# Plain and gated MLPs of a transformer kernel: one wide product for both halves of the input

## The edit

The high and low halves of the input lie side by side in one tensor `a2`. In the changed units one product of 512 columns multiplies a high weight tile with both halves, and its two results land in the two halves of a PSUM bank; the low tiles follow, with 256 columns into the first half. The two bank halves are added afterwards: ScalarE copies the second half, VectorE adds the first. In the plain chunk ScalarE now also does the square and its rounding, and one of the ada steps of a chunk now stands between VectorE's sum and its `hl` subtraction. The first and the last chunk of each MLP keep the old form. A plain MLP's wide units all use banks 5 and 6; a gated one's gate units use 6 and 7, its up units 4 and 5.

```diff
-        ah = sb("ah", [P, CT, S], F32R)
-        al = sb("al", [P, CT, S], F32R)
+        a2 = sb("a2", [P, CT, 2, S], F32R)
...
+        ah, al = a2[:, :, 0], a2[:, :, 1]
...
+        p_low, p_full = wflat[:, 1024:1536], wflat[:, 1536:2048]
+        g_low, g_full, u_low, u_full = (st[:, 4096 + 512 * k:4608 + 512 * k] for k in range(4))
...
+        def by_c(a):
+            return a.rearrange("p (c n) -> p c n", c=2)
+
+        def both(b, half):
+            return ps[:, b:b + 2, half * S:half * S + S]
...
+            def gated_chunk(cs, k, gate_used, buf):
+
+                act.wait_ge(w_used, gate_used)
+                A.activation(by_c(g_low), both(6, 1), ACT.Copy).then_inc(g_copied, 1)
+                act.wait_ge(g_sum, k)
+                A.activation(hr, g_full, ACT.Silu).then_inc(gated, 1)
+                act.wait_ge(w_used, gate_used + 1)
+                A.activation(by_c(u_low), both(4, 1), ACT.Copy).then_inc(u_copied, 1)
+                act.wait_ge(h_sq, cs + 1)
+                A.activation(hh[:, buf].rearrange("p c n -> p (c n)"), hs, ACT.Copy).then_inc(h_hi, 1)
+
+            def plain_chunk(cs, k, used_units, buf):
+
+                act.wait_ge(w_used, used_units)
+                A.activation(by_c(p_low), both(5, 1), ACT.Copy).then_inc(p_copied_low, 1)
+                act.wait_ge(p_sum, k + 1)
+                act.wait_ge(h_sq, cs)
+                A.activation(hr, p_full, ACT.Relu).then_inc(gated, 1)
+                act.wait_ge(gated, cs + 1)
+                act.wait_ge(h_hi, cs)
+                act.wait_ge(h_ready, cs)
+                A.activation(hs, hr, ACT.Square).then_inc(h_sq, 1)
+                act.wait_ge(h_sq, cs + 1)
+                A.activation(hh[:, buf].rearrange("p c n -> p (c n)"), hs, ACT.Copy).then_inc(h_hi, 1)
+
             def mlp(n0, c0):
+                k0 = 0 if n0 == U_MLP0 else CH1 - 2
+
                 def body(i):
                     for j in range(MLP_BODY):
-                        chunk(i * MLP_BODY + (c0 + j), up_end(n0, i, j, 2, MLP_BODY), 4 + j, False, j)
+                        used = up_end(n0, i, j, 2, MLP_BODY)
+                        if isinstance(i, int) and j == 0:
+                            chunk(c0, used, 4, False, 0)
+                        else:
+                            plain_chunk(i * MLP_BODY + (c0 + j), i * MLP_BODY + (k0 + j - 1), used, j)
...
+            def gated_chunk(cs, k, buf):
+
+                dve.wait_ge(g_copied, k)
+                V.tensor_tensor(by_c(g_full), both(6, 0), by_c(g_low), ALU.add).then_inc(g_sum, 1)
+                dve.wait_ge(u_copied, k)
+                V.tensor_tensor(by_c(u_full), both(4, 0), by_c(u_low), ALU.add).then_inc(u_sum, 1)
+                dve.wait_ge(u_sum, k)
+                dve.wait_ge(gated, cs + 1)
+                dve.wait_ge(h_ready, cs)
+                V.tensor_tensor(hs, hr, u_full, ALU.mult).then_inc(h_sq, 1)
+                dve.wait_ge(h_sq, cs + 1)
+                dve.wait_ge(h_hi, cs + 1)
+                V.tensor_tensor(flat(hl[:, buf]), hs, flat(hh[:, buf]).bitcast(F32), ALU.subtract).then_inc(h_ready, 1)
+
             def mlp(n0, c0, b0, nb):
+                k0 = 0 if n0 == U_MLP0 else CH1 - 2
+
                 def body(i, with_ada=True):
                     k = 0
                     for j in range(MLP_BODY):
-                        chunk(i * MLP_BODY + (c0 + j), 4 + j, False, j)
+                        cs = i * MLP_BODY + (c0 + j)
+                        wide = not (isinstance(i, int) and i == 0 and j == 0)
+                        if wide:
+                            kw = i * MLP_BODY + (k0 + j)
+                            dve.wait_ge(p_copied_low, kw)
+                            V.tensor_tensor(by_c(p_full), both(5, 0), by_c(p_low), ALU.add).then_inc(p_sum, 1)
+                        else:
+                            chunk(cs, 4, False, j)
+                        if with_ada:
+                            ada_add(i + b0, k)
+                            k += 1
+                        if wide:
+                            dve.wait_ge(h_sq, cs + 1)
+                            dve.wait_ge(h_hi, cs + 1)
+                            V.tensor_tensor(flat(hl[:, j]), hs, flat(hh[:, j]).bitcast(F32), ALU.subtract).then_inc(h_ready, 1)
                         for q in range(2):
                             u = n0 + 2 * j + 2 + q
                             split(u + 2 * MLP_BODY * i if isinstance(i, int) else (u, i), slot(u))
-                            for _ in range((2, 2, 1)[j] if q else (1, 1, 1)[j]):
-                                if with_ada:
-                                    ada_add(i + b0, k)
-                                    k += 1
+                            if with_ada and (q or j < 2):
+                                ada_add(i + b0, k)
+                                k += 1
...
+            def wide_unit(n, s, b):
+
+                unit_wait(n)
+                wh, wl = w_view(whi, s, CT, AW), w_view(wlo, s, CT, AW)
+                for m in range(AW // P):
+                    for c in range(CT):
+                        T.matmul(bank(b + m), wh[:, c, m * P:(m + 1) * P], a2[:, c].rearrange("p k n -> p (k n)"),
+                                 start=(c == 0), stop=False)
+                    for c in range(CT):
+                        ins = T.matmul(bank(b + m, S), wl[:, c, m * P:(m + 1) * P], ah[:, c], start=False,
+                                       stop=(c == CT - 1))
+                ins.then_inc(w_used, 1)
+
             def mlp(n0, c0, stage_name, b0, nb):
 
-                def up_(n, s, cs, b, name=None):
-                    if not isinstance(cs, int) or cs - c0 >= MLP_BODY:
-                        pe.wait_ge(gated, cs - (MLP_BODY - 1))
-                    a_unit(n, s, b, ah, al, name)
+                k0 = 0 if n0 == U_MLP0 else CH1 - 2
+
+                def up_(n, s, k, at_end):
+                    if at_end:
+                        pe.wait_ge(gated, c0 + 1)
+                        a_unit(n, s, 4, ah, al)
+                    else:
+                        if not isinstance(k, int) or k > 0:
+                            pe.wait_ge(p_sum, k)
+                        wide_unit(n, s, 5)
 
                 def body(i):
                     st_ = isinstance(i, int)
                     for j in range(MLP_BODY):
                         u = n0 + 1 + 2 * j + (2 * MLP_BODY * i if st_ else 0)
-                        up_(u if st_ else (u, i), slot(u), i * MLP_BODY + (c0 + j + 1), 4 + (j + 1) % MLP_BODY)
+                        up_(u if st_ else (u, i), slot(u), i * MLP_BODY + (k0 + j),
+                            st_ and i * MLP_BODY + j == CH1 - 2)
                         if n0 == U_MLP1 and st_ and i == nb and j == 0:
                             ada_cols()
                         if n0 == U_MLP1 and st_ and i * MLP_BODY + j == CH1 - 2:
@@ -2187,9 +2290,10 @@
 
                 entry_unit(n0, slot(n0), 4, ah, al, stage_name)
                 body(0)
-                with pe.Fori(1, nb) as i:
+                fixed = min(nb, (CH1 - 1) // MLP_BODY - 1)
+                with pe.Fori(1, fixed) as i:
                     body(i)
-                for i in range(nb, (CH1 - 1) // MLP_BODY):
+                for i in range(fixed, (CH1 - 1) // MLP_BODY):
                     body(i)
                 if n0 == U_MLP1:
                     return
@@ -2198,19 +2302,29 @@
 
             def swiglu(n0, c0, stage_name, gates):
 
-                def pair(u, i, cs, b, name=None):
-                    if not isinstance(cs, int) or cs - c0 >= FFN_BODY:
-                        pe.wait_ge(h_sq, cs - (FFN_BODY - 1))
-                    a_unit(u if i is None else (u, i), slot(u), b, ah, al, name)
-                    a_unit(u + 1 if i is None else (u + 1, i), slot(u + 1), b + 1, ah, al)
-
+                def pair(u, i, k):
+                    if not isinstance(k, int) or k > 0:
+                        pe.wait_ge(g_sum, k)
+                    wide_unit(u if i is None else (u, i), slot(u), 6)
+                    if isinstance(k, int) and k == k0:
+                        pe.wait_ge(h_sq, c0 + 1)
+                    if not isinstance(k, int) or k > 0:
+                        pe.wait_ge(u_sum, k)
+                    wide_unit(u + 1 if i is None else (u + 1, i), slot(u + 1), 4)
+
+                k0 = 0 if n0 == U_FFN1 else CH2 - 2
                 last = (CH2 - 1) // FFN_BODY - 1
 
                 def body(i):
                     st_ = isinstance(i, int)
                     for j in range(FFN_BODY):
                         u = n0 + 2 + 3 * j + (3 * FFN_BODY * i if st_ else 0)
-                        pair(u, None if st_ else i, i * FFN_BODY + (c0 + j + 1), 4 + 2 * ((j + 1) % FFN_BODY))
+                        if st_ and i == last and j == FFN_BODY - 1:
+                            pe.wait_ge(g_sum, k0 + CH2 - 2)
+                            a_unit(u, slot(u), 6, ah, al)
```

(48 more changed lines are left out.)

## The computation

```python
h = h + squared_relu_mlp(rms_norm(h, mlp_norm[layer]), w_up[layer], w_down[layer])   # relu(x @ w_up) ** 2 @ w_down, two layers
...
return (jax.nn.silu(h @ w_gate) * (h @ w_up)) @ w_down                               # swiglu, used twice
...
mod = c_act @ w_ada[l] + b_ada[l]                                                    # 1024 x 9216, for one row
```

## Where the time went without the edit

| | |
|---|---|
| time, median of 3 (lowest to highest) | 1212.42 us (1212.23 to 1212.66) |
| the profiled execution: time, span | 1212.66 us, 1211.0 us |
| TensorE busy, share of the span | 1180.5 us, 97% |
| VectorE busy | 838.8 us, 69% |
| ScalarE busy | 598.1 us, 49% |
| granted TensorE clock, mean | 0.998 |
| `hl` subtraction on VectorE (L1423), mean of one | 692 ns |
| 256-column products of `a_unit` (L1839 to L1841) | 1296 each |

### Profiler output for the unedited kernel

The page is one execution under the profiler, slowest core; times in us unless marked ns, Lnnn a source line. Parts: engine busy times, 40 slices in busy tenths (PEclk is TensorE's granted clock), DMA queues, the critical chain, the costliest instruction groups (busy, mean ns, idle before and its releaser), DMA issues.

```text
span 1211.0 us, 19661 instructions
## 1 busy us (share of the span) xinstructions
PE 1180.5 (97%) x7827; PEld 1072.5 (89%) x7827; DVE 838.8 (69%) x1127; ACT 598.1 (49%) x791; POOL 73.6 (6%) x111
## 2 busy tenths in 40 slices
PE   8999999999999999999999999999999999999997
PEld 8897899999889789999989999998988888999996
DVE  6676798888866669888576654457986866544545
ACT  5545544444545554444465334346756756434343
POOL 9200011110000001110000000000000000000000
PEclk9999999999999999999999999999999999999999
DMA  7633598997453259987635655544651053656560
GB/s 252 225 115 102 212 366 307 322 313 276 132 196 126 70 209 343 322 308 279 203 107 185 199 187 195 173 150 157 192 193 51 31 198 120 209 176 197 172 202 35
DMA packets 143241, 236.38 MB, mean 195 GB/s; under 512 B 6358, under 2 KB 106951, under 8 KB 143175
## 3 DMA queue, kind: packets, MB, share of 16 engines
q1 hardware_dynamic: 130402, 196.73, 48.8%
q0 software_dynamic: 10400, 37.77, 8.6%
q10 hardware_dynamic: 2372, 0.96, 0.3%
HBM read 234.37 MB, written 1.05 MB: 194 GB/s over the span
## 4 chain that ended last, share of the span: by engine, by line
PE 92%; DVE 4%; ACT 2%; issue 1%; POOL 0%; DVEq 0%; ACTq 0%; POOLq 0%
PE ps L1839 13%; PE ps L1841 13%; PE ps L1840 13%; PE ps L1949 10%; PE ps L1951 10%; PE ps L1953 10%; PE ps L1886 2%; PE ps L1888 2%; PE ps L1887 2%; PE ps L2038 1%; PE ps L2040 1%; PE ps L2039 1%; PE ps L2120 1%; PE ps L1973 1%; PE ps L1913 1%
## 5 line engine op out<-in xcount | busy, mean ns | idle before, releaser
L1065 DVE TENSOR_TENSOR wlo<-raw,whi 128x2048 fp32r<-128x2048 f32 (+2 forms) x185 | 417.3, 2260 | 194.3 <-ACT whi L610 193.9
L610 ACT ACTIVATE whi<-raw 128x2048 fp32r<-128x2048 f32 (+2 forms) x185 | 348.6, 1887 | 230.4 <-PE ps L1953 128.4
L1839 PE MATMUL ps<-ah,whi 128*128 128x256 f32 x1296 | 367.2, 283 | 3.3 <-DVE wlo L1538 1.4
L1840 PE MATMUL ps<-al,whi 128*128 128x256 f32 x1296 | 366.7, 283 | 0.0
L1841 PE MATMUL ps<-ah,wlo 128*128 128x256 f32 x1296 | 366.7, 283 | 0.0
L1839 PEld LDWEIGHTS ps<-ah,whi 128*128 128x128 f32 x1296 | 248.5, 192 | 6.2 <-DVE wlo L1538 1.7
L1840 PEld LDWEIGHTS ps<-al,whi 128*128 128x128 f32 x1296 | 248.6, 192 | 1.8
L1841 PEld LDWEIGHTS ps<-ah,wlo 128*128 128x128 f32 x1296 | 248.6, 192 | 0.0
L1949 PE MATMUL ps<-whi,hh 128*128 128x512 f32 x376 | 116.6, 391 | 0.0
L1951 PE MATMUL ps<-wlo,hh 128*128 128x512 f32 x376 | 116.1, 390 | 0.0
L1953 PE MATMUL ps<-whi,hl 128*128 128x512 f32 x376 | 116.0, 390 | 0.0
(11 more groups left out here) (415 smaller groups left out, 1788.6 us busy)
## 6 DMA issues: line engine op xcount, KB each, us to landing
stage<-in_w_ada_dram POOLq DMA_DIRECT2D x72, 512.0 KB, 6.7
raw<-in_w_up_dram SPq DMA_DIRECT2D x32, 1024.0 KB, 6.4
raw<-in_w_down_dram SPq DMA_DIRECT2D x32, 1024.0 KB, 7.5
raw<-in_ffn_w_gate_dram SPq DMA_DIRECT2D x22, 1024.0 KB, 5.3
raw<-in_ffn_w_up_dram SPq DMA_DIRECT2D x22, 1024.0 KB, 5.3
raw<-in_ffn_w_down_dram SPq DMA_DIRECT2D x22, 1024.0 KB, 5.0
raw<-in_moba_w_qkv_dram SPq DMA_DIRECT2D x11, 1024.0 KB, 7.4
raw<-in_w_in_dram SPq DMA_DIRECT2D x10, 1024.0 KB, 5.2
```

The costliest lines, as they stand in the source:

```text
L610: A.activation(whi[:, s, 0:size], raw[:, s, 0:size], ACT.Copy).then_inc(w_hi, 1)
L1065: V.tensor_tensor(wlo[:, s, 0:size], raw[:, s, 0:size], whi[:, s, 0:size].bitcast(F32), ALU.subtract).then_inc(w_lo, 1)
L1839: T.matmul(o, wmh, xh[:, c], start=(c == 0), stop=False)
L1840: T.matmul(o, wmh, xl[:, c], start=False, stop=False)
```

## Timing with the edit

The edit hardly moved the run time (-0.31%).

The changed kernel takes 1210.31 us (median) beside 1212.67 us for the kernel before, ratio 0.9969, 95% interval 0.9954 to 0.9984: faster by 2.4 us, outside the forecast range. The ratio compares means, and three of the 17 executions before took 1220.7 to 1222.3 us; without these it is 0.998, as for the medians. The profiled execution has a span of 1208.7 us (before 1211.0) at the same clock.

What follows compares the result with a forecast made beforehand. The prediction took TensorE to bound the kernel where the change acts. It summed 1212.4 - 12.3 (merged products) + 4 (TensorE waits in plain MLPs) to near 1204 us, and predicted 1203.5 us, range 1199 to 1209 us.

Steps and rivals of the forecast that it cites:

- What bounds the kernel outside the plain MLPs, and what a product costs: Mid-stage, where the change acts: TensorE bounds; products start 0.120 us apart at 256 columns, 0.228 us at 512.
- The size of TensorE's saving: In 64 changed plain and gated MLP units: 1,024 merged pairs save 0.012 us each, 12.3 us less.
- Gated copies and adds fit into idle time: In the gated MLPs, two added copies and two adds per chunk fit into idle time.
- The length of VectorE's loop in the plain MLPs: Three plain-MLP chunks: 28.8 us busy plus about 5.5 us waits, 34.3 us, against 33.1 us that TensorE needs.
- the rival for a slower kernel: Plain MLPs: waits twice as long, or ada traffic delaying weights; nine bodies lose about 1.7 us each, 1216 us; slower 0.04.
- The rings hide some 3 us of that in each plain MLP: Plain MLPs: rings hide some 3 us of VectorE's waits each; over nine loop bodies about 4 us return as TensorE waits.
- The sums: Whole kernel: 1212.4 - 12.3 + 4, near 1204 us; the stated prediction was 1203.5 us.
- The named rival for a slower kernel, DMA traffic: Plain MLPs: ada traffic, already at 323 GB/s and DMA share 0.95, delays the weights; ends at 1216 us; slower 0.04.

## Review

### Why the prediction was wrong

**What bounds the kernel outside the plain MLPs, and what a product costs: right.** The forecast took 0.120 us for a 256-column product and 0.228 us for one of 512, both as the distance between starts. In the plain MLPs of the changed kernel TensorE no longer set the pace, as told below. Eight wide products took 1.81 to 1.84 us there and eight narrow ones 0.96 us. The Trainium skill ("TensorE: Matmul & The Clock Gate", section "Back-to-back issue gap") gives a gap of N/2.4 + 2.5 ns for isolated products, 109 and 216 ns here, so by it two halves would cost only 2.5 ns more than one whole; for a stream with a weight load ahead of each product the same section gives about 131 ns at 512 columns. The traces, streams of that kind, agree with neither: 120 and 227 ns are the commonest gaps, 13 to 14 ns over N/2.4, and the measured gaps decide.

**The size of TensorE's saving: right mechanism, 1.2 us too large.** Forecast were 12.3 us for 1,024 merged pairs in 64 units. Where TensorE was not held up (all wide products kept, and VectorE squaring again in the plain chunks), the two plain MLPs became 2.50 and 2.51 us shorter and the gated ones 3.03 and 3.02 us, 11.1 us in all. A steady gated pair saved 0.37 us of the 0.38 forecast; the first pair of each gated MLP saved only 0.08 to 0.10 us (12.21 and 12.23 us before, 12.13 after), since there TensorE waits for low weights that came no sooner (two waits, 1.4 us, where it had been 0.9 us).

**Gated copies and adds fit into idle time: right.** The gated MLPs took 150.5 us each instead of 153.5 in every run with wide products there; with the plain MLPs put back to their old form, and only the gated ones changed, the kernel took 1206.5 us against 1212.6 us before.

**The length of VectorE's loop in the plain MLPs: right.** Forecast were 34.3 us for three chunks, 5.5 us of it waits for ScalarE, against TensorE's 33.1 us. Three down units of the changed kernel stood 11.32, 11.32 and 11.48 us apart, 34.1 us in all, and 33.1 us (3 x 11.03) once the loop was shortened. The waits in a chunk were mostly 0.91 us for ReLU, square and rounding and 1.04 us for the high-part copy behind them; from 140 to 300 us they sum to 27.6 us, 5.9 us for three chunks. They were not twice as long as forecast, as the rival for a slower kernel had it.

**"The rings hide some 3 us of that in each plain MLP": the step that failed.** The forecast set the weight buffers against VectorE's longer loop and let only about 4 us come back as TensorE waits. The buffers hid nothing. They can hide a deficit here only while VectorE has a lead, and it enters these MLPs without one. I took its position from the middle of the stage: in the kernel before, its first operation of a chunk starts at 203.63 us, 1.2 us after TensorE finished the unit at 202.44 us. At the entry it is another. The down unit starts when TensorE has ended the second up unit, and VectorE gets to that unit's result only later, first in the kernel before, then in the changed one:

```profile
146.28 0.68 PE L1949 MATMUL ps<-whi,hh 128*128 128x512 f32 x2
151.49 0.68 DVE L1420 TENSOR_TENSOR work<-work 128x512 f32<-128x512 f32 x1
```

```profile
146.25 0.70 PE L2032 MATMUL ps<-whi,hh 128*128 128x512 f32 x2
150.62 0.68 DVE L1499 TENSOR_TENSOR work<-ps,work 128x512 f32<-128x512 f32 x1
155.13 2.29 DVE L1114 TENSOR_TENSOR wlo<-raw,whi 128x2048 fp32r<-128x2048 f32 x1 [1.04 <-ACT whi L624]
```

The old kernel starts 5.2 us late and then catches up: 5.2, 3.4, 1.6, 1.1 us in four chunks. The changed one starts 4.4 us late, and its loop is longer than TensorE's, so it never catches up: it stays 4.4 to 4.6 us late in all chunks beside the ada steps. Already the next down unit waits, its weights ready at 157.42 us (155.13 + 2.29) for a start at 157.57 us. With the square given back to VectorE it caught up from 4.4 to 0.8 us within the first plain MLP. And with the ada steps of the first loop body cut, so that VectorE was only 1.1 us late one chunk on, the second plain MLP ran eight down units at TensorE's pace and slowed down when VectorE was 4.4 us late again. So the size of about 3 us was sound (4.4 us where TensorE begins to wait, less the 1.1 us of the middle of the stage), but it was used up before the stage began. Nine loop bodies of 1.0 us each are 9 us, not the 4 us forecast.

**The sums.** By its own terms, nine bodies of 1.2 us less twice 3 us, the forecast should have put 4.8 us and not 4 back, and its sum of 1204.1 us was lowered to 1203.5 us without a term for it. Of the 6.8 us up to the measured 1210.3 us, some 5 us are the TensorE waits, 1.2 us the saving and 0.6 us that lowering.

**The main cause of the measured outcome.** In the plain MLPs VectorE and ScalarE wait for each other once per chunk, because after VectorE's sum ScalarE has ReLU, the exact square and its rounding to do in a row, in front of the weight copy that VectorE needs next (before, it was ReLU and one rounding square, with VectorE squaring beside it). With the wide products left alone and the exact square given back to VectorE, the kernel took 1201.3 us instead of 1210.3 us, though VectorE then had 120.5 us of work in a stretch of 132 us instead of 106.2 us. This hand-over alone ate 9.0 us of a gain of 11.3 us; 8.7 of the 9.0 us show in the two plain MLPs. The named rival for a slower kernel, DMA traffic, is out as the main cause: with all loads kept and the ada sums halved the kernel also took 1201.2 us (one execution).

ScalarE and VectorE took their operations in program order here, and that turns a wait for one result into a wait for all behind it. The Trainium skill ("TensorE: Matmul & The Clock Gate", the table of specifications at its head) calls the queues of ScalarE and VectorE strictly first in, first out; the traces agree: in one chunk of the changed kernel a weight copy started on ScalarE at 164.52 us, right behind the rounding, although TensorE had freed its buffer by 157.57 us and its data had landed at 158.26 us; ScalarE had meanwhile idled 4.50 us for VectorE's sum. Putting the copy ahead of ReLU was not tried.

### What to carry to other kernels

Before moving work from a busy engine to an idle one, draw the loop between them: if the moved steps stand between the busy engine and the next thing it needs, it pays their latency, and the engine with less work may be the slower one, as VectorE was here with 106.2 us of work against 120.5 us. Compare that loop, waits included, with the bound engine's period, and when it is longer by even 0.3 us, multiply by the number of turns. A ring hides a deficit only if the slow engine has a lead at the entry of the stage, so read its position there and not in the middle.

### What the runs showed beyond expectation

A wait that ends just in time hardly shows. From 140 to 300 us the changed kernel's TensorE lost 0.29 us per chunk against its own pace, about 4 us, while the wait list gives the product rows 0.3 us and the weight-load rows 3.5 us:

```profile
PEld ps L2032 <- DVE wlo L1114: 2.2, 9, 0.3
PEld ps L2032 <- issue: 1.3, 5, 0.4
PE ps L2032 <- DVE wlo L1114: 0.3, 1, 0.3
```

After such a wait the next two starts were both late: at the down unit that starts at 157.57 us, the first down product came 0.34 us after the last narrow one instead of 0.12, the second 0.31 us after the first instead of 0.23. The distance between equal units is the surer measure.

VectorE's subtractions took 0.69 us for 512 columns and 2.29 us for 2048 in all runs. The Trainium skill ("VectorE: DVE Perf Modes", the section on the TRN2 errata) gives 691 and 2291 ns for an fp32 tensor_tensor of these lengths, and the traces agree.
